# First list of experts head by head, row sums among the second tile's projections, and 15 of the first tile's row sums on VectorE

## The chip, the cores and the metric

The kernel runs on one core of a Trainium2 chip. The metric is the device time of one execution in microseconds. Names: PE is TensorE, PEld its weight loads, DVE VectorE, ACT ScalarE, POOL GpSimd, SP the engine that issues most plain DMAs. All data is float32, so one matrix multiply of the program is two records on TensorE.

## The reference

A trunk of two layers over 256 tokens with D = 1024. Layer 0 mixes tokens by gated linear attention (GLA, chunks of 64), layer 1 by differential attention. After each, a product-key retrieval picks 128 experts per token and adds their rows:

```python
def block(x_blk):                                   # 128 tokens: one tile
    qry = (x_blk @ w_query).reshape(T, 8, 2, 128)
    scores = jnp.einsum('thpd,hpnd->thpn', qry, sub_keys)
    top_s, top_i = lax.top_k(scores, 16)            # per head and half
    cand_s = top_s[:, :, 0, :, None] + top_s[:, :, 1, None, :]
    ...
    best_s, best_pos = lax.top_k(cand_s.reshape(T, 8, 256), 16)
    idx = jnp.take_along_axis(cand_i, best_pos, axis=-1)
    gate = jax.nn.softmax(best_s, axis=-1)
    u, vsel = expert_u[idx], expert_v[idx]
    act = gelu(jnp.einsum('thkd,td->thk', u, x_blk))
    return jnp.einsum('thk,thkd->td', gate * act, vsel)
```

Every token has its own 128 experts, in each of two layers, so 4 x 128 = 512 gathers of 128 rows (u and v side by side, 8 KB) are needed.

## The kernel before

The program writes out the order of each engine by hand. Tokens lie on 128 partitions; there are two token tiles per layer, four "tiles" of 128 picks in all, and one numbering of gathers from 0 to 511 (`ROWS`). For each gather n:

- GpSimd issues an indirect DMA of 1 MB (line 326) into a slot. `homes()` gives the slots: nine for the first 128 gathers (`EARLY`), ten afterwards (`LATE`). The slots work0 to work3 hold the weights of the GLA output projection until the second tile's halves are done, so gathers 5 and 7 wait for `out_done` 3 and 4. A slot that was used before waits for `v_used` of its last gather.
- VectorE makes the dot product of the u half with the normalised token rows (`dot`, line 1370).
- ScalarE makes Gelu, the weight, and a diagonal matrix of the weights (`expert_weights`, lines 874, 879, 888), two or four gathers at a time.
- TensorE multiplies the diagonal by the v half, two 128x512 multiplies that add up in two PSUM banks (`expert_sum`, line 528), and raises `v_used`.

Time is counted in ticks, one for each gather. `at(t)` in an engine's program emits everything of the gather stream that is due before tick t; other work stands between by numbers such as `QUERY_T`, `ADD_T` and `SEARCH`. On TensorE a sum n has the tick `SUM_T[n]`, n + 6 in the first tile.

Ahead of the stream lies the head of the program. Tile by tile it makes GLA's projections (`rows`, line 408; v, r and out, in halves of 512 columns), the GLA output (`gla_out`, lines 457 and 461), its normalisation (`o_rows`, line 1174), transposes (`o_transposes`, 477) and the output projection `rows("out", ...)`. The first tile is finished first: its queries (`query`, line 501, 32 small multiplies for two heads) and scores (516) run inside the second tile's v projection. VectorE then searches the scores of two heads (`search`, lines 1414 to 1474) and raises `listed`; the search is a chain of small steps, each waiting for the last. Only then may gathers 0 to 31 start. The stream's sums begin after `rows("out", 3)`, with the second block's queries.

## Time and profile before

| | |
|---|---|
| median of 3 runs | 1594.83 us (1593.88 to 1595.12) |
| profiled execution | 1594.89 us |
| its span, first to last instruction | 1593.1 us |
| mean granted TensorE clock | 0.965 |
| busy: PE, PEld | 1368.5 us (86%), 678.9 us (43%) |
| busy: DVE, ACT, POOL | 955.3 (60%), 539.8 (34%), 568.1 us (36%) |
| moved by DMA | 619.33 MB, mean 389 GB/s |
| waits of GpSimd's gathers for row sums (line 528) | 819.6 us, 473 times |

Busy time is the union of an engine's instructions; "idle before, releaser" is how long an engine stood before an instruction and what it waited for last. The DMA share is the mean busy share of the core's 16 DMA engines. In the chain of work that ended last, durations are those by which the chain advanced.

### The profile page before, as it was taken

What the parts mean: (1) busy time and instruction counts of PE and PEld (TensorE: products, weight loads), DVE (VectorE), ACT (ScalarE), POOL (GpSimd) and SP (SyncE); (2) the same over time, 40 slices, a digit from 0 to 9 for tenths busy, and PEclk for the clock granted to TensorE, in tenths of its full rate; (3) what the DMA queues carried; (4) which work ended last, traced back from release to release, by engine and by line L of the source; (5) the groups of instructions that cost most, each with busy time, mean ns of one, the idle gap of its engine ahead of it and who ended that gap; (6) DMA issues with size and microseconds to landing.
All of it is one profiled execution on the core that took longest, in us unless ns stands there. A gap on an engine that the chain in (4) does not pass through costs nothing.

```text
span 1593.1 us, 14572 instructions
## 1 busy us (share of the span) xinstructions
PE 1368.5 (86%) x4153; PEld 678.9 (43%) x4153; DVE 955.3 (60%) x2393; ACT 539.8 (34%) x1655; POOL 568.1 (36%) x532
## 2 busy tenths in 40 slices
PE   7899999899876999879998699788899887777776
PEld 6546555445432443334465344343355432332232
DVE  2325767887784434663567766575447787544544
ACT  2321432323223223661423413465232323332322
POOL 1001354443353433443343333244354343333330
PEclk9999999999998999899999899899999999999999
DMA  8316899999999999999999999999999999999995
GB/s 355 140 53 236 323 420 421 421 421 421 421 421 416 422 422 421 419 399 410 421 420 421 415 420 421 412 415 385 423 420 421 421 420 422 422 421 421 422 421 224
DMA packets 84869, 619.33 MB, mean 389 GB/s; under 512 B 10228, under 2 KB 10264, under 8 KB 11192
## 3 DMA queue, kind: packets, MB, share of 16 engines
q0 software_dynamic: 74768, 551.65, 83.7%
q1 hardware_dynamic: 9648, 66.72, 10.3%
q8 instruction: 34, 0.56, 0.1%
q14 instruction: 43, 0.35, 0.1%
q10 hardware_dynamic: 376, 0.05, 0.0%
HBM read 617.34 MB, written 1.05 MB: 388 GB/s over the span
## 4 chain that ended last, share of the span: by engine, by line
PE 44%; DMA 38%; ACT 7%; DVE 7%; issue 3%; POOL 0%; SPq 0%; ACTq 0%; POOLq 0%; DVEq 0%
PE banks L528 27%; DMA arena<-in_peer_uv_dram,hnT 26%; PE banks L552 6%; DMA spare<-in_peer_uv_dram,hnT 5%; PE banks L408 5%; PE banks L673 2%; DVE arena L1370 2%; DMA raw<-in_peer_uv_dram,hnT 2%; DMA rt<-in_diff_lambda_k_dram 2%; DMA work<-in_peer_uv_dram,hnT 2%; PE banks L501 2%; ACT g_e L888 2%; ACT hnT L879 1%; DVE spare L1370 1%; ACT hnT L874 1%
## 5 line engine op out<-in xcount | busy, mean ns | idle before, releaser
L528 PE MATMUL banks<-arena,g_e 128*128 128x512 f32 x1192 | 581.4, 621 | 131.7 <-ACT g_e L888 130.7
L326 POOL DMA_INDIRECT arena<-in_peer_uv_dram,hnT x298 | 323.6, 1086 | 505.1 <-PE banks L528 498.4
L528 PEld LDWEIGHTS banks<-arena,g_e 128*128 128x128 f32 x1192 | 220.1, 196 | 407.4 <-issue 213.7
L1370 DVE CUSTOM_DVE_ANT_0 arena<-arena,hrows 128x1024 f32<-128x1024 f32 x208 | 252.6, 1222 | 151.8 <-DMA arena<-in_peer_uv_dram,hnT 151.8
L874 ACT ACTIVATE hnT<-hnT 128x2 f32<-128x2 f32 (+1 forms) x240 | 48.7, 203 | 694.5 <-DVE hnT L1370 694.4
L528 PE MATMUL banks<-raw,g_e 128*128 128x512 f32 x420 | 203.2, 616 | 33.2 <-ACT g_e L888 29.1
L888 ACT ACTIVATE g_e<-ident,hnT 128x128 f32<-128x128 f32 x512 | 175.6, 393 | 0.0
L326 POOL DMA_INDIRECT raw<-in_peer_uv_dram,hnT x105 | 115.6, 1101 | 161.7 <-PE banks L528 158.9
L1370 DVE CUSTOM_DVE_ANT_0 arena<-arena,banks 128x1024 f32<-128x1024 f32 x90 | 109.6, 1219 | 83.6 <-DMA arena<-in_peer_uv_dram,hnT 83.6
L326 POOL DMA_INDIRECT spare<-in_peer_uv_dram,hnT x53 | 62.0, 1171 | 213.9 <-DVE hnT L1474 133.0
L528 PEld LDWEIGHTS banks<-raw,g_e 128*128 128x128 f32 x420 | 77.6, 196 | 126.8 <-issue 84.7
L879 ACT ACTIVATE hnT<-hnT,arena 128x1 f32<-128x1 f32 x512 | 121.4, 286 | 27.6 <-DVE arena L1486 4.5
L1370 DVE CUSTOM_DVE_ANT_0 raw<-raw,hrows 128x1024 f32<-128x1024 f32 x79 | 96.2, 1222 | 53.3 <-DMA raw<-in_peer_uv_dram,hnT 53.1
L528 PE MATMUL banks<-work,g_e 128*128 128x512 f32 x224 | 110.8, 624 | 19.8 <-ACT g_e L888 19.6
L552 PE MATMUL banks<-arena,work 128*128 128x512 f32 x256 | 125.2, 597 | 0.0
L528 PE MATMUL banks<-spare,g_e 128*128 128x512 f32 x212 | 101.0, 599 | 5.5 <-ACT g_e L888 5.5
L326 POOL DMA_INDIRECT work<-in_peer_uv_dram,hnT x56 | 60.5, 1081 | 107.0 <-PE banks L528 82.6
L1370 DVE CUSTOM_DVE_ANT_0 work<-work,hrows 128x1024 f32<-128x1024 f32 x56 | 68.6, 1225 | 44.3 <-DMA work<-in_peer_uv_dram,hnT 44.1
L501 PEld LDWEIGHTS banks<-arena 128*128 128x128 f32 x512 | 70.4, 191 | 39.9 <-issue 39.9
L673 PEld LDWEIGHTS banks<-work,arena 128*128 128x128 f32 x512 | 70.0, 192 | 37.7 <-issue 37.7
L552 PEld LDWEIGHTS banks<-arena,work 128*128 128x128 f32 x256 | 49.2, 192 | 63.0 <-issue 61.6
L501 PE MATMUL banks<-arena 128*128 128x128 f32 x512 | 71.2, 275 | 0.8 <-issue 0.8
(214 smaller groups left out, 1242.0 us busy)
## 6 DMA issues: line engine op xcount, KB each, us to landing
arena<-in_diff_in_dram SPq DMA_DIRECT2D x24, 1024.0 KB, 9.3
arena<-in_peer_query_dram SPq DMA_DIRECT2D x16, 1024.0 KB, 9.8
arena<-in_gla_in_dram POOLq DMA_DIRECT2D x5, 2048.0 KB, 23.4
arena<-in_peer_query_dram SPq DMA_DIRECT2D x4, 2048.0 KB, 8.0
...
```

The costliest lines, as they stand in the source:

```text
L326: pool.indirect_dma_start(pair(n), None, table, bass.IndirectOffsetOnAxis(ap=places[:, o:o + 1].bitcast(u32), axis=0)).then_inc(S(f"pair_l ...
L408: last = nc.tensor.matmul(dst, hnT[:, m, k, :], w[:, k * 512:(k + 1) * 512], start=(k == 0), stop=(k == KD - 1))
L501: last = nc.tensor.matmul(dst[:, g * P:(g + 1) * P], ar(A_WQ + b * WBLK + k * 512 + g * P, P), ar(A_HN + m * D + k * P, P), start=(k == 0) ...
L528: last = nc.tensor.matmul(bank(2 * (tile % NT) + half), diags[:, n % DIAGS * P:(n % DIAGS + 1) * P], v_row(n)[:, half * 512:(half + 1) * 512],
L552: last = nc.tensor.matmul(dst, x1(X_T, k * P, P), ar(A_HALF[halves % 4] + k % (KD // 2) * 512, 512), start=(k == 0), stop=(k == KD - 1))
L673: last = nc.tensor.matmul(bank(4 + b)[:, g * P:(g + 1) * P], ar(w, P), x1(X_T, k * P, P), start=(k == 0), stop=(k == KD - 1))
L874: A(acts[:, o:o + size], dots[:, o:o + size], ACT.Gelu).then_inc(S("gelu_done"), 1)
L879: A(weights[:, o:o + 1], acts[:, o:o + 1], ACT.Copy, scale=ar(A_GG + o, 1)).then_inc(S("weighted"), 1)
L888: A(diags[:, n % DIAGS * P:(n % DIAGS + 1) * P], ident[:], ACT.Copy, scale=weights[:, o:o + 1]).then_inc(S("diag_ready"), 1)
L1370: V.tensor_tensor_reduce(out=u_row(n), in0=u_row(n), in1=normed, scale=1.0, scalar=0.0, op0=ALU.mult, op1=ALU.add, accum_out=dots[:, o:o + ...
```

## The change

Four things are done together.

The first list is made head by head. The first block's 32 query multiplies are split in two halves of 16, each with its own copy, two score multiplies and copy; `first_search(j)` searches one head, and raises `first_listed` or `listed`. GpSimd starts gathers 0 to 15 on `first_listed`. The third state update of GLA, `gla_state(2)`, stands between the two searches.

The first ten gathers use five slots twice (`FIRST`), the four work slots come after. So gathers 5 to 9 wait for the row sums 0 to 4, gathers 10 and 11 for `out_done` 3, gathers 12 and 13 for `out_done` 4.

The row sums 0 to 10 stand inside the second tile's block of queries and its output projection. For that the transposes of the second tile use other banks, and the diagonals and weights of the first gathers stand ahead of the block's copy on ScalarE. The ticks of the searches, additions and queries that follow are moved.

Fifteen of the first tile's rows (14, 22, ... 126) are left out of the diagonals and sums, and added by one three-operand instruction each on VectorE into the residual rows; their slots wait for `v_added`.

```diff
-SEARCH = [0, 6, 28, 50, 66, 84, 100, 112] + [t + SEARCH_T + PAIR_T * b for t in BASE for b in range(LISTS)]
+SEARCH = [0, 11, 30, 52, 66, 84, 100, 112] + [t + SEARCH_T + PAIR_T * b for t in BASE for b in range(LISTS)]
-GATE_LAG, SETTLE_FIRST = 4, 8
-ADD_T, HN2_T = (8, 10), 12
-QUERY_T, QUERY_TICKS = {2: 10, 3: 22, 4: 38, 5: 56, 6: 74, 7: 90}, 14
-TURN2_T = 16
+GATE_LAG, SETTLE_FIRST = 4, 4
+SUMS_T, OUT2_T = 6, 9
+ADD_T, HN2_T = (14, 18), 20
+QUERY_T, QUERY_TICKS = {2: 17, 3: 25, 4: 40, 5: 57, 6: 74, 7: 90}, 14
+TURN2_T = 23
...
 ROW = 2 * D
-EARLY = ("spare", "raw0", "raw1", 6144, 4096, "work0", "work1", "work2", "work3")
+FIRST = ("spare", "raw0", "raw1", 6144, 4096)
+EARLY = ("work0", "work1", "work2", "work3", "spare", "raw0", "raw1", 6144, 4096)
 LATE = (8192, 10240, 12288, 14336, 20480, "spare", "raw0", "raw1", 6144, 4096)
...
-        at = EARLY[n % len(EARLY)] if n < SLOTS else LATE[(n - SLOTS) % len(LATE)]
+        if n < 2 * len(FIRST):
+            at = FIRST[n % len(FIRST)]
+        elif n < SLOTS:
+            at = EARLY[(n - 2 * len(FIRST)) % len(EARLY)]
+        else:
+            at = LATE[(n - SLOTS) % len(LATE)]
         home.append(at)
 HOME, TURNS, BEFORE = homes()
+ADDED = [n for n in range(14, SLOTS) if n % 8 == 6]
+SUMMED = [n for n in range(ROWS) if n not in ADDED]
+def summed_to(n):
+    return sum(k <= n for k in SUMMED)
+def added_to(n):
+    return sum(k <= n for k in ADDED)
...
-                if n % LIST == 0:
+                if n == 0:
+                    pool.wait_ge(S("first_listed"), 1)
+                elif n == TOPK:
+                    pool.wait_ge(S("listed"), 1)
+                elif n % LIST == 0:
                     pool.wait_ge(S("listed"), n // LIST + 1)
-                if n == EARLY.index(4096):
+                if n == FIRST.index(4096):
                     pool.wait_ge(S("kv_done"), 3)
-                if n == EARLY.index("work0"):
+                if n == 2 * len(FIRST) + EARLY.index("work0"):
                     pool.wait_ge(S("out_done"), 3)
-                if n == EARLY.index("work2"):
+                if n == 2 * len(FIRST) + EARLY.index("work2"):
                     pool.wait_ge(S("out_done"), 4)
                 if n == SLOTS:
                     pool.wait_ge(S("scores_done"), 4 * NT)
-                if BEFORE[n] >= 0:
-                    pool.wait_ge(S("v_used"), BEFORE[n] + 1)
+                if BEFORE[n] in ADDED:
+                    pool.wait_ge(S("v_added"), added_to(BEFORE[n]))
+                elif BEFORE[n] >= 0:
+                    pool.wait_ge(S("v_used"), summed_to(BEFORE[n]))
...
+                    if paced is not None:
+                        at(paced + (k + 1) / 2)
...
-                if m:
-                    pe.wait_ge(S("states_ready"), 3)
-                else:
+                if m == 0:
...
+                        if n == 1:
+                            at(SUMS_T + 3 * (KD * g + k + 1) / (4 * KD))
...
                 tile = n // SLOTS
                 if n % SLOTS == 0 and tile >= NT:
                     pe.wait_ge(S("h_updated"), 2 * (tile - NT + 1))
-                pe.wait_ge(S("diag_ready"), n + 1)
+                if n == 0:
+                    pe.wait_ge(S("states_ready"), 3)
+                pe.wait_ge(S("diag_ready"), summed_to(n))
                 wait_landed(pe, n)
+                slot = (summed_to(n) - 1) % DIAGS
...
+                    if summed not in ADDED:
+                        expert_sum(summed)
...
+            def first_query(half):
+                pe.wait_ge(S("wq_loaded0"), 16)
+                pe.wait_ge(S("hn2T_ready"), 2)
+                dst = bank(unit_bank("query", 0))
+                for g in (2 * half, 2 * half + 1):
+                    for k in range(KD):
+                        last = nc.tensor.matmul(dst[:, g * P:(g + 1) * P], ar(A_WQ + k * 512 + g * P, P),
+                                                ar(A_HN + k * P, P), start=(k == 0), stop=(k == KD - 1))
+                last.then_inc(S(("query0_half_done", "query_done")[half]), 1)
+            def first_scores(half):
+                pe.wait_ge(S(("query0_half_out", "query_out")[half]), 1)
+                if half == 0:
+                    pe.wait_ge(S("keys_loaded"), 16)
+                dst = bank(unit_bank("scores", 0))
+                for g in (2 * half, 2 * half + 1):
+                    last = nc.tensor.matmul(dst[:, g * P:(g + 1) * P], ar(A_QRY + g * P, P),
+                                            ar(A_KEYT + g * P, P), start=True, stop=True)
+                last.then_inc(S(("scores0_half_done", "scores_done")[half]), 1)
+            def first_head():
                 hn2_transposes(0)
-                query(0, 0)
+                unit("query", 0)
+                first_query(0)
+            def second_head():
+                unit("scores", 0)
+                first_scores(0)
+                first_query(1)
...
-            rows("v", 3, {0: lambda: gla_kv(1), 3: first_query, 4: lambda: scores(0, 0)})
+            rows("v", 3, {0: lambda: gla_kv(1), 3: first_head, 4: second_head, 5: lambda: first_scores(1)})
...
-            rows("out", 2)
-            rows("out", 3)
+            rows("out", 2, paced=OUT2_T)
+            rows("out", 3, paced=OUT2_T + KD // 2)
...
+            def first_query_out(half):
+                act.wait_ge(S(("query0_half_done", "query_done")[half]), 1)
+                A(ar(A_QRY + half * 256, 256), bank(unit_bank("query", 0))[:, half * 256:(half + 1) * 256], ACT.Copy
+                  ).then_inc(S(("query0_half_out", "query_out")[half]), 1)
...
+                    if n in ADDED:
+                        continue
+                    o, turn = n % PICKS, summed_to(n) - 1
...
-            query_out(0)
-            scores_out(0)
+            first_query_out(0)
+            first_scores_out(0)
+            first_query_out(1)
+            first_scores_out(1)
             v_out(3)
             act.preload_act_table(ACT.Silu)
             r_out(2)
             r_out(3)
+            at(1)
             o_squares(1)
             o_root(1)
+            at(SUMS_T + 2)
             query_out(1)
+            at(SUMS_T + 3)
...
+            def added(n):
+                if added_to(n) > 1:
+                    dve.wait_ge(S("v_added"), added_to(n) - 1)
+                dve.wait_ge(S("weighted"), n + 1)
+                o = n % PICKS
+                V.scalar_tensor_tensor(out=h[:, 0, :], in0=v_row(n), scalar=weights[:, o:o + 1], in1=h[:, 0, :],
+                                       op0=ALU.mult, op1=ALU.add).then_inc(S("v_added"), 1)
...
+                    for n in ADDED:
+                        if SUM_T[n] == ticks:
+                            added(n)
...
+            def first_search(j):
+                sc, cand, e = scores_of(0), ar(A_CAND, 256), ar(A_EQ, 256)
+                dve.wait_ge(S(("scores0_half_out", "scores_out")[j]), 1)
...
+                two_rounds((2 * j, 2 * j + 1), lambda i: sc[:, i * NK:(i + 1) * NK], A_TS, A_TI)
+                ts, tif = A_TS + 2 * j * TOPK, A_TIF + 2 * j * TOPK
+                step(V.tensor_copy(ar(tif, 2 * TOPK), ar(A_TI + 2 * j * TOPK, 2 * TOPK).bitcast(u32)))
+                step(V.tensor_tensor(cand.rearrange("p (a b) -> p a b", a=TOPK),
+                                     ar(ts, TOPK).unsqueeze(2).broadcast_to([P, TOPK, TOPK]),
+                                     ar(ts + TOPK, TOPK).unsqueeze(1).broadcast_to([P, TOPK, TOPK]), ALU.add))
+                ordered()
+                two_rounds((j,), lambda i: cand, A_BS, A_BP)
+                c = j * TOPK
+                bs, bp = A_BS + c, A_BP + c
+                last = V.tensor_tensor(ar(A_GG + c, TOPK), ar(bs, TOPK), ar(bs, 1).broadcast_to([P, TOPK]), ALU.subtract)
...
+                V.tensor_tensor(places[:, c:c + TOPK].bitcast(i32), ar(A_IJ, TOPK), ar(A_IJ + TOPK, TOPK),
+                                ALU.add).then_inc(S(("first_listed", "listed")[j]), 1)
...
-                dve.wait_ge(S("v_used"), (tile + 1) * SLOTS)
+                dve.wait_ge(S("v_used"), summed_to((tile + 1) * SLOTS - 1))
+                if tile == 0 and ADDED:
+                    dve.wait_ge(S("v_added"), len(ADDED))
...
-            search(0, 0)
+            first_search(0)
             gla_state(2)
+            first_search(1)
+            at(SUMS_T)
             o_rows(1)
             search(0, 1)
```

TensorE from the end of the second tile's r projection on, before. L408 with arena is the projection, L501 a query block, L477 transposes, L516 scores, L408 with work the output projection, L528 row sums (two multiplies for each row):

```order
L408 MATMUL banks<-arena,hnT 128x512 x2
L501 MATMUL banks<-arena 128x128 x32
L477 MATMUL banks<-ident,arena 128x128 x8
L516 MATMUL banks<-arena 128x128 x4
L408 MATMUL banks<-work,hnT 128x512 x16
L528 MATMUL banks<-spare,g_e 128x512 x2
L528 MATMUL banks<-raw,g_e 128x512 x4
L528 MATMUL banks<-arena,g_e 128x512 x2
```

And in the changed kernel (L434 projection, L528 query block, L502 transposes, L541 scores, L556 row sums):

```order
L434 MATMUL banks<-arena,hnT 128x512 x2
L528 MATMUL banks<-arena 128x128 x10
L556 MATMUL banks<-spare,g_e 128x512 x2
L528 MATMUL banks<-arena 128x128 x11
L556 MATMUL banks<-raw,g_e 128x512 x2
L528 MATMUL banks<-arena 128x128 x10
L556 MATMUL banks<-raw,g_e 128x512 x2
L528 MATMUL banks<-arena 128x128
L502 MATMUL banks<-ident,arena 128x128 x8
L541 MATMUL banks<-arena 128x128 x4
L434 MATMUL banks<-work,hnT 128x512
L556 MATMUL banks<-arena,g_e 128x512 x2
```

Sums 0 to 2 now stand inside the query block, and sum 3 is the first of eight inside the output projection, which stood in one piece of 16.

ScalarE after the second tile's r projection, before. L765 are copies out of PSUM, L825 the squares for GLA's norm, L831, L864 and L865 table loads, L838 the scaled transposes:

```order
L765 ACTIVATE arena<-banks 128x512 [waits r_done] x2
L825 ACTIVATE arena,stat<-banks 128x256 [waits gla_o_done]
L825 ACTIVATE arena,stat<-banks 128x256 x3
L831 ACT_TABLE_LOAD
L737 ACTIVATE stat<-stat 128x4 [waits mean_ready]
L765 ACTIVATE arena<-banks 128x512 [waits query_done,scores_done]
L838 ACTIVATE hnT<-banks,gains 128x128 [waits o_transposed] x8
L765 ACTIVATE arena<-banks 128x512 [waits scores_done]
L864 ACT_TABLE_LOAD
```

And changed (L822 copies, L892 squares, L932 the gate's exponential, L933 and L898 table loads, L942 Gelu with its load, L947 weights):

```order
L822 ACTIVATE arena<-banks 128x512 [waits r_done] x2
L932 ACT_TABLE_LOAD
L932 ACTIVATE arena<-arena 128x32 [waits gate_args]
L933 ACT_TABLE_LOAD
L892 ACTIVATE arena,stat<-banks 128x256 [waits gla_o_done]
L892 ACTIVATE arena,stat<-banks 128x256 x3
L898 ACT_TABLE_LOAD
L794 ACTIVATE stat<-stat 128x4 [waits mean_ready]
L942 ACT_TABLE_LOAD
L942 ACTIVATE hnT<-hnT 128x2 [waits u_dotted]
L947 ACTIVATE hnT<-hnT,arena 128x1 [waits gelu_done,settled]
```

The gate's exponential with its table load, and the Gelu load behind it, moved ahead of the squares; Gelu and weights of the first gathers moved ahead of the copy of query block 1.

GpSimd from gather 4 on, before:

```order
L326 DMA arena<-in_peer_uv_dram,hnT 128x2048 [waits kv_done]
L326 DMA work<-in_peer_uv_dram,hnT 128x2048 [waits out_done]
L326 DMA work<-in_peer_uv_dram,hnT 128x2048
L326 DMA work<-in_peer_uv_dram,hnT 128x2048 [waits out_done]
L326 DMA work<-in_peer_uv_dram,hnT 128x2048
L326 DMA spare<-in_peer_uv_dram,hnT 128x2048 [waits v_used]
```

And changed:

```order
L350 DMA arena<-in_peer_uv_dram,hnT 128x2048 [waits kv_done]
L350 DMA spare<-in_peer_uv_dram,hnT 128x2048 [waits v_used]
L350 DMA raw<-in_peer_uv_dram,hnT 128x2048 [waits v_used] x2
L350 DMA arena<-in_peer_uv_dram,hnT 128x2048 [waits v_used] x2
L350 DMA work<-in_peer_uv_dram,hnT 128x2048 [waits out_done]
L350 DMA work<-in_peer_uv_dram,hnT 128x2048
L350 DMA work<-in_peer_uv_dram,hnT 128x2048 [waits out_done]
L350 DMA work<-in_peer_uv_dram,hnT 128x2048
```

The work slots moved from gathers 5 to 8 to gathers 10 to 13, behind five gathers that wait for row sums.

## Rows read from the trace of the kernel before

**Rows 1.** The page: mean busy share of the DMA engines in 40 slices, in tenths.

```profile
DMA  8316899999999999999999999999999999999995
```

**Rows 2.** Windows. Columns: stretch and length in us, busy time of each engine, clock, DMA share, GB/s.

```profile
134.00:144.95 10.95, 10.76 (x29) 5.12 (x28) 10.40 (x32) 0.60 (x1) 0.00 (x0) 1.00 0.70 268
144.95:164.60 19.65, 18.26 (x114) 12.93 (x115) 7.10 (x22) 7.74 (x22) 4.78 (x5) 1.00 0.99 401
164.60:180.00 15.40, 15.40 (x37) 6.84 (x36) 10.87 (x43) 5.46 (x18) 5.55 (x5) 1.00 0.49 169
180.00:480.00 300.00, 269.59 (x919) 142.74 (x917) 238.30 (x652) 93.60 (x318) 136.16 (x123) 0.98 1.01 421
180.00:1560.00 1380.00, 1185.69 (x3487) 572.36 (x3485) 872.25 (x2138) 479.13 (x1526) 550.49 (x502) 0.96 1.01 418
```

**Rows 3.** Timeline of GpSimd: start, us, instruction [idle before, releaser].

```profile
144.95 0.99 POOL L326 DMA_INDIRECT spare<-in_peer_uv_dram,hnT  x1 [132.96 <-DVE hnT L1474]
...
150.01 0.94 POOL L326 DMA_INDIRECT arena<-in_peer_uv_dram,hnT  x1 [0.30 <-issue]
169.34 1.42 POOL L326 DMA_INDIRECT work<-in_peer_uv_dram,hnT  x1 [18.39 <-PE banks L408]
...
176.20 1.32 POOL L326 DMA_INDIRECT work<-in_peer_uv_dram,hnT  x1 [4.20 <-PE banks L408]
```

**Rows 4.** The chain that ended last, 150 to 200 us: start, us, what.

```profile
151.23 1.91 PE banks L408 x4
153.15 7.14 PE banks L501 x64
...
162.19 13.73 PE banks L408 x32
...
196.81 3.44 PE banks L528 x8
```

**Rows 5.** Timeline of TensorE, 118 to 147 us.

```profile
118.82 7.38 PE L501 MATMUL banks<-arena 128*128 128x128 f32 x64 [0.83 <-issue]
...
146.34 0.67 PE L457 MATMUL banks<-arena 128*128 128x256 f32 x2 [1.58 <-issue]
```

**Rows 6.** Timeline of VectorE, 128 to 158 us.

```profile
128.78 0.88 DVE L1414 MAX8 arena<-arena 128x8 f32<-128x128 f32 x4 [8.49 <-ACT arena L765]
...
144.49 0.19 DVE L1474 TENSOR_TENSOR hnT<-arena 128x32 int32<-128x32 f32 x1
144.59 1.65 DVE L1161 SCALAR_TENSOR_TENSOR arena<-arena,stat,banks 128x256 f32<-128x256 f32 x4
...
157.69 1.66 DVE L1174 SCALAR_TENSOR_TENSOR arena<-banks,stat,arena 128x256 f32<-128x256 f32 x4
```

**Rows 7.** Timeline of ScalarE, 153 to 172 us.

```profile
153.18 0.60 ACT L765 ACTIVATE arena<-banks 128x512 f32<-128x512 f32 x1 [12.94 <-PE banks L408]
...
155.26 1.28 ACT L831 ACT_TABLE_LOAD   x1
...
163.56 1.28 ACT L864 ACT_TABLE_LOAD   x1
164.85 0.23 ACT L864 ACTIVATE arena<-arena 128x32 f32<-128x32 f32 x1
165.10 1.28 ACT L865 ACT_TABLE_LOAD   x1
166.40 0.20 ACT L874 ACTIVATE hnT<-hnT 128x2 f32<-128x2 f32 x1
171.11 0.48 ACT L879 ACTIVATE hnT<-hnT,arena 128x1 f32<-128x1 f32 x2 [4.51 <-DVE arena L1486]
171.50 0.69 ACT L888 ACTIVATE g_e<-ident,hnT 128x128 f32<-128x128 f32 x2
```

**Rows 8.** Timeline of VectorE: dot products that wait for a gather.

```profile
175.49 1.23 DVE L1370 CUSTOM_DVE_ANT_0 work<-work,hrows 128x1024 f32<-128x1024 f32 x1 [3.63 <-DMA work<-in_peer_uv_dram,hnT]
...
178.61 1.23 DVE L1370 CUSTOM_DVE_ANT_0 work<-work,hrows 128x1024 f32<-128x1024 f32 x1 [0.83 <-DMA work<-in_peer_uv_dram,hnT]
```

**Rows 9.** Source line 1199, the nearest operation to the added one: duration ns min/median/max.

```profile
L1199 DVE SCALAR_TENSOR_TENSOR hrows<-h,stat,hrows x4: 745/748/751, 114.8 to 188.5; 128x512 f32<-128x512 f32 x4
```

66 lines of the change are left out of this document (50 added, 16 removed).

## The prediction

> **What bounds the kernel now.** I read the slices of the page first, then a table by stage, then each engine's own timeline between 118 and 203 us. The DMA line [rows 1] is at 9 from the sixth slice to the last but one: the gathers of expert rows set the pace. One gather fetches 128 rows of 8 KB, 1.0486 MB; at the 421 GB/s of [rows 2] that is 2.49 us, and 512 of them take 1275 us of the 1593.1. From 180 to 480 us the DMA share is 1.01, over 180 to 1560 us 1.01 at 418 GB/s [rows 2]. So what happens after 180 us can be improved only where that share falls, and nearly all that can be won or lost lies before, in transfer time left unused. From 134 to 180 us that is 10.95 x 0.30 + 19.65 x 0.01 + 15.4 x 0.51 = 11.4 us [rows 2]. The hole in it stands in GpSimd's timeline [rows 3]: five gathers are issued from 144.95 to 150.01, the sixth only at 169.34, after 18.39 us of waiting for TensorE, the eighth at 176.20. Those two waits are for the first and second half of the second tile's output projection, whose weights lie in the "work" slots. By 180 us, 10.95 x 268 + 19.65 x 401 + 15.4 x 169 kB = 13.4 MB have come; less two query blocks of 2.1 MB and 1.4 MB left of a third (an estimate), that is about 7.5 gathers.
>
> TensorE is the other party. It is busy 15.40 of the 15.40 us from 164.6 to 180 [rows 2], and its chain runs without a break from 151 us to past 200 [rows 4]. Its units: a 128x512 matrix multiply 13.73 / 16 = 0.86 us; a row sum of two such 1.72 (3.44 for two); a query block of 32 small ones 7.14, so 0.223 each [rows 4].
>
> **The first list.** Before, the first block of queries starts at 118.82 [rows 5] and the search of two heads runs from 128.78 to 144.68 [rows 6], 15.9 us. Now the first 16 of 32 query matmuls (3.6 us) lead to a half copy and two score matmuls, so the search starts 4.3 us earlier, at 124.5 (the 3.6 us of the other queries, and 0.7 for halved scores and copies). One head's search lies between half of 15.9, 8.0, and all of it; rows of half the width halve, while some 20 ordered steps keep their fixed part, so I take 9.1. The first list is ready at 133.6 and the first gather goes out at 133.9, 11.1 us earlier (bounds 4 and 12). The second head's search now stands behind the third state update, which waits for TensorE until about 136.0, and ends at 146.8 instead of 144.7. No one needs it before gather 16. By putting the state update, at 144.59 before [rows 6], ahead, the change also takes away the 1.58 us for which TensorE waited before the second tile's GLA output [rows 5]: query block 1 starts at 153.15 - 1.6 = 151.5.
>
> **Where the stream then stops.** Gathers 0 to 4 and the query blocks keep the DMA busy to about 159.5: from 134, 3 us of the block under way, 12.5 of gathers, 5 of a block, and the last block, issued at 151.6, 5 more. Before, it was busy to about 165. Gathers 5 to 9 now reuse the five first slots, so each needs the row sum of gather n-5; gathers 10 and 11 need the first half of the output projection, 12 and 13 the second. All of these wait for TensorE in its written order, and there the row sums now stand among the projections.
>
> The first sum needs a diagonal from ScalarE. With the 1.6 us, the last silu copy starts at 151.6 (153.18 before [rows 7]) and takes 0.6. Behind it now stand: an exponential table load 1.28, the exponential 0.23, a Gelu load 1.28 (the steps of [rows 7] at 163.56 to 166.38, which stood behind the projection's transposes before), so the squares of the second tile begin at 155.0; they take 1.5 (from the copy's end to the square-root load at 155.26); square-root load and root 1.5, to 158.0; another Gelu load 1.28; Gelu, weight and diagonal, 1.1 (the rows from 171.11 on [rows 7]). The first diagonal is ready at 160.4. TensorE reaches its place after ten of the 32 query matmuls, at 151.5 + 2.2 = 153.8, and stands for 6.6 us; the whole of block 1 and everything after it stands behind. VectorE's normalisation rows come 1.2 us later than at 157.69 [rows 6], which TensorE doesn't feel.
>
> Then, by TensorE's rows and its written order: sum 0 to 162.1, eleven matmuls, sum 1 to 166.3, ten, sum 2 to 170.3; the last matmul, transposes and scores 0.2 + 1.9 (the 1.9 between 160.29 and 162.19 [rows 4]), to 172.4. Output half 0, 6.9 us, has four sums in it, 6.9: done at 186.1. Output half 1 has another four, done at 199.9; its last sum takes gather 10, issued at 186.3, with its partner 11 in use at 195.6 (on an idle queue the first of two was used 6.15 us after its issue at 169.34, the second 9.27 [rows 3, 8]); diagonal at 197.7, a wait of 0.3. So 200.2. The same by balance: 175.92, where the projection ended before [rows 4], - 1.6 + 6.6 + 11 x 1.72 + 0.3 = 200.1.
>
> Gathers now: 5 at 162.3, 6 at 166.5, 7 at 170.5, 8 at 175.0, 9 at 178.4, 10 and 11 at 186.3 and 187.9, 12 at 200.2. Each of these goes to an empty queue. From 12 on slots are free (14 to 18 have theirs by 196, 19 and 20 by 204), issues are 1.27 us apart (four steps from 144.95 to 150.01), and the DMA is full from about 202.
>
> **The sum.** Before, the DMA is full from the issue of gather 7, 176.20 [rows 3]. Now from that of gather 12, at 200.2. That is 24.0 us later with five more gathers behind it: 24.0 - 5 x 2.49 = 11.6 us lost. A second count: by 202.0, 12 gathers have come; before, 7.5 + 22 x 421 / 1048.6 = 16.3. The 4.3 are 10.8 us. I take 11.4. The profiled execution of before took 1594.89 us, 1.8 us outside its span; with 11.4 it is 1606.3. The median shown is 0.06 less: 1606.2.
>
> **The fifteen rows on VectorE.** TensorE is relieved of 15 x 1.72 = 25.8 us, all of it after gather 14, and there DMA, not TensorE, is full [rows 2]: worth 0 at the end. The added instruction (1024 wide, two inputs in memory) isn't in the trace; between a dot product of that width, 1.22 [rows 8], and two of the 512-wide three-operand form, 1.50 [rows 9]. I take 1.45, 22 us. VectorE idles 300 - 238.3 = 61.7 us between 180 and 480 [rows 2], so it fits beside, with 40 left. The queue behind it: gather 23 waits for the first such sum, which stands behind the second tile's normalised rows. By the same steps that is about 222 us, and what has been issued lasts until 202 + 11 x 2.49 = 229.6; 5 us in hand with 1.8 from issue to first bytes. If this cover went, each added sum could cost up to 3 us once, until the ring has filled again: 0 taken, +5 the bound. Below nothing it can't go, as a share of 1.01 leaves nothing to fill until 480. The moved query times and second search (tick 11 instead of 6) are counted in ticks of gathers, so they follow the stream: 0.
>
> **A page against a row.** Loading a table took 1.28 us in the trace, and the exponential began at 164.85, as soon as it ended [rows 7]. The Trainium skill (ScalarE: Activation LUTs, What ACT_TABLE_LOAD costs) puts 2.66 us on each switch, with a drain of 1.38. The row shows no such drain between load and use. By the page's figure the four switches ahead of the first diagonal would be an estimated 5.5 us longer, and the time 1611.7.
>
> **Rivals.** (1) TensorE doesn't stand at the first sum, because the diagonal comes before 153.8. For it: only table loads and small operations are in the way. Against: four loads in written order. Then gather 12 goes out 6.6 us earlier: +4.8, 1599.6. 8 in 100. (2) Faster: the ring of five slots turns over while the projections run, and the early start is kept. Place: the issue of gather 12, which must come before 176.2 + 12.45 = 188.65, so TensorE must end the projection 11.6 us before my time; that takes sums hidden in its pauses. All of the 11.1 us kept gives 1583.7. For it: five pairs land before 155 and wait. Against it: [rows 4] leaves no pause between 151 and 200 to hide a sum in. 7 in 100. (3) The two shifts cancel within 3 us: 1594.8; 3 in 100. (4) Each of the four table switches costs 1.4 us more than its row shows: the stall is 12.1 us, 1611.8; 3 in 100. (5) A second hole after 202, because sums, additions and VectorE's search don't free the slots in time while the queue is short: 1.5 to 5 us more, 1609 to 1611; 10 in 100. (6) That gathers don't start earlier at all, the list being late: their five transfers then slide back by up to 11 us into time that is empty now, the first diagonal is still last to come, and the time is as forecast; it is inside the first case.
>
> **How the numbers follow.** The forecast has 69 in 100, itself from 1603 to 1609 (two counts 0.8 apart, one more or less us in the stall, landing times). The range takes in rival 1's lower price with a little room, and rivals 4 and 5: 1598 to 1613. About 0.2% (3 us) is what can be told from no change here. Faster 0.07, within 0.03, slower 0.90.
>
> **What would show it.** In the changed profile: first gather at about 134; TensorE idle 5 to 8 us before the first 128x512 row sum, released by ScalarE, at about 160; the sixth gather at 162, the eleventh at 186, the thirteenth at 200, each with a wait for TensorE before it; DMA share near 0.4 from 160 to 200 and 1.01 from 204 to 480; everything from tile 2 on later by the same 11 to 12 us. It is wrong if the thirteenth gather goes out before 189, if the DMA share falls again between 204 and 300, or if the shift seen at 480 is not the one seen at the end.

## The result and the profile after

The changed kernel took **1608.68 us** (median of 4 runs, 1606.82 to 1610.24), the kernel before 1594.36 us beside it (4 runs, 1593.33 to 1595.12): ratio 1.0090, interval 1.0072 to 1.0107, so 14.3 us slower. The forecast was 1606.2, slower, with 1603 to 1609 as its own range and 1598 to 1613 with the rivals. The profiled execution took 1606.82 us, its span 1605.0.

From the page of the changed kernel: the share of the DMA engines in 40 slices of 40 us, and what they moved.

```profile
DMA  8317599999999999999999999999999999999995
GB/s 354 136 53 288 183 395 421 421 421 421 421 420 422 421 421 422 414 405 412 420 421 421 418 406 421 421 420 381 423 421 421 420 422 421 422 421 422 421 422 218
```

Against [rows 1] only the digits of the fourth and fifth slices differ. In GB/s, 288, 183 and 395 stand in slices four to six where the page of before has 236, 323 and 420. The stream starts earlier and then has a hole. The table by stage shows it closely (window, its length, busy time of PE, PEld, DVE, ACT and POOL with counts, granted clock, DMA share, GB/s):

```profile
134.00:144.95 10.95, 10.95 (x33) 4.73 (x33) 10.30 (x41) 0.60 (x1) 3.60 (x4) 1.00 1.00 397
144.95:164.60 19.65, 12.81 (x63) 8.18 (x64) 9.07 (x24) 10.28 (x25) 0.94 (x1) 0.83 0.71 290
164.60:180.00 15.40, 15.40 (x65) 9.09 (x64) 5.63 (x18) 5.57 (x20) 3.75 (x4) 1.00 0.75 265
180.00:202.00 22.00, 21.76 (x62) 10.33 (x61) 9.12 (x31) 2.57 (x10) 2.97 (x4) 1.00 0.39 143
202.00:220.00 18.00, 11.53 (x49) 7.45 (x48) 11.93 (x33) 5.41 (x11) 9.55 (x9) 0.81 0.98 393
...
202.00:480.00 278.00, 230.97 (x794) 125.99 (x793) 235.80 (x638) 85.45 (x280) 129.91 (x111) 0.92 1.01 419
```

Unused transfer time from 134 to 202 us is 19.65 x 0.29 + 15.4 x 0.25 + 22 x 0.61 = 23.0 us; [rows 2] have 11.4 of it to 180 us and none after, as the share from there is 1.01. The difference is 11.6 us. From 202 us the stream is full again, and the gap stays. Counted in bytes the loss is larger: from 134 to 480 us the kernel before moves 404 GB/s and the changed one 387, which over 346 us is 5.9 MB, or 14.0 us at 421 GB/s. A share of 0.75 went with 265 GB/s here and one of 1.01 with 421, so while few gathers are under way the share makes the unused time look too small.

GpSimd's timeline of the changed kernel shows where the hole is (start, duration, line, operation, and in brackets the idle time ahead and what ended it):

```profile
132.54 0.99 POOL L350 DMA_INDIRECT spare<-in_peer_uv_dram,hnT  x1 [120.58 <-DVE hnT L1614]
...
162.36 0.94 POOL L350 DMA_INDIRECT spare<-in_peer_uv_dram,hnT  x1 [23.84 <-PE banks L556]
...
186.36 0.94 POOL L350 DMA_INDIRECT work<-in_peer_uv_dram,hnT  x1 [6.79 <-PE banks L434]
...
200.60 0.94 POOL L350 DMA_INDIRECT work<-in_peer_uv_dram,hnT  x1 [12.06 <-PE banks L434]
```

The first gather goes out 12.41 us earlier than in [rows 3] (2.0 of it is the earlier head, see below); the sixth waits for the first row sum, the eleventh and the thirteenth for the halves of the output projection. In all 13 gathers are out at 200.60, where 18 were out before (its thirteenth went at 184.45). TensorE's timeline has the cause:

```profile
149.10 2.40 PE L528 MATMUL banks<-arena 128*128 128x128 f32 x20
158.33 3.75 PE L556 MATMUL banks<-spare,g_e 128*128 128x512 f32 x4 [6.84 <-issue]
...
164.39 1.88 PE L556 MATMUL banks<-raw,g_e 128*128 128x512 f32 x4
```

TensorE stands 6.84 us before the first row sum, then works through the block of queries, the projection and eleven row sums, with one more wait of 0.24 us before row sum 10. The first row sum takes 3.75 us, the next nine 1.88 and row sum 10, behind that wait, 1.98. (Rows of one group overlap the next, so in the sum a row sum counts 1.72.)

**Two frames.** Almost everything of this profile stands about 2.0 us earlier than in the profile before already at 117 us, where nothing of the change has acted. The rows at 58 us are eight transposes of GLA's keys; first the kernel before, then the changed one:

```profile
58.31 1.97 PE L420 MATMUL banks<-ident,raw 128*128 128x128 f32 x8 [4.42 <-DVE raw L1139]
```

```profile
57.66 1.09 PE L446 MATMUL banks<-ident,raw 128*128 128x128 f32 x8 [2.94 <-DVE raw L1214]
```

The same eight transposes take 1.97 or 1.09 us and begin 0.65 us apart. In a second profile of the changed kernel itself (a0 below) they take 1.65 us, and the first query multiply stands at 118.51 instead of 116.85 (118.82 in [rows 5]). So the head differs from one execution of the same kernel to the next, and the change has no part in it. In a0, with a head like that of before, the first gather stands at 134.20, the sixth at 164.02, the thirteenth at 202.69. With heads that are nearly equal, gather 128 is issued 14.1 us later than before, the last one 12.9, and the span is 13.8 us longer. So the profile shows 13 to 14 us, the medians 14.3.

### The profile page after: what moved, and what is told of

Read it like the earlier page. It is cut to its first block, busy times and chain, and to the rows that moved or that the text cites. A ratio compares the mean times of both kernels' runs of the same rounds, so it can differ in the third digit from the quotient of the medians.

```text
span 1605.0 us, 14455 instructions
## 1 busy us (share of the span) xinstructions
PE 1352.8 (84%) x4093; PEld 670.6 (42%) x4093; DVE 974.4 (61%) x2422; ACT 539.9 (34%) x1643; POOL 567.0 (35%) x532
## 4 chain that ended last, share of the span: by engine, by line
PE 42%; DMA 38%; DVE 8%; ACT 7%; issue 5%; POOL 1%; ACTq 0%; SPq 0%; POOLq 0%; DVEq 0%
DMA arena<-in_peer_uv_dram,hnT 28%; PE banks L556 25%; PE banks L581 6%; PE banks L434 4%; DMA work<-in_peer_uv_dram,hnT 4%; DMA raw<-in_peer_uv_dram,hnT 3%; DVE arena L1445 2%; PE banks L702 2%; DMA rt<-in_diff_lambda_k_dram 2%; ACT g_e L958 2%; ACT hnT L947 1%; PE banks L528 1%; DVE h L1455 1%; ACT hnT L942 1%; POOL work L350 1%
## 5 line engine op out<-in xcount | busy, mean ns | idle before, releaser
L556 PE MATMUL banks<-arena,g_e 128*128 128x512 f32 x1188 | 578.4, 620 | 129.6 <-ACT g_e L958 129.2
L556 PEld LDWEIGHTS banks<-arena,g_e 128*128 128x128 f32 x1188 | 219.0, 196 | 403.1 <-issue 212.8
L942 ACT ACTIVATE hnT<-hnT 128x2 f32<-128x2 f32 (+1 forms) x240 | 48.8, 203 | 713.3 <-DVE hnT L1445 712.9
L556 PE MATMUL banks<-raw,g_e 128*128 128x512 f32 x416 | 205.1, 624 | 41.2 <-ACT g_e L958 37.3
L958 ACT ACTIVATE g_e<-ident,hnT 128x128 f32<-128x128 f32 x497 | 171.4, 393 | 1.6 <-ACT hnT L947 0.2
L350 POOL DMA_INDIRECT spare<-in_peer_uv_dram,hnT x53 | 57.6, 1087 | 214.3 <-DVE hnT L1614 120.6
L556 PEld LDWEIGHTS banks<-raw,g_e 128*128 128x128 f32 x416 | 77.0, 198 | 133.3 <-issue 78.1
L947 ACT ACTIVATE hnT<-hnT,arena 128x1 f32<-128x1 f32 x512 | 121.3, 286 | 22.6 <-ACT hnT L942 0.4
L556 PE MATMUL banks<-work,g_e 128*128 128x512 f32 x180 | 96.1, 666 | 32.4 <-ACT g_e L958 31.9
L556 PE MATMUL banks<-spare,g_e 128*128 128x512 f32 x204 | 102.5, 627 | 15.5 <-ACT g_e L958 8.7
L1445 DVE CUSTOM_DVE_ANT_0 work<-work,hrows 128x1024 f32<-128x1024 f32 x53 | 64.6, 1219 | 31.7 <-DMA work<-in_peer_uv_dram,hnT 31.7
L528 PEld LDWEIGHTS banks<-arena 128*128 128x128 f32 x448 | 63.7, 196 | 38.2 <-issue 38.2
L702 PE MATMUL banks<-work,arena 128*128 128x128 f32 x512 | 70.8, 275 | 0.0
```

The costliest lines, as they stand in the source:

```text
L350: pool.indirect_dma_start(pair(n), None, table, bass.IndirectOffsetOnAxis(ap=places[:, o:o + 1].bitcast(u32), axis=0)).then_inc(S(f"pair_l ...
L528: last = nc.tensor.matmul(dst[:, g * P:(g + 1) * P], ar(A_WQ + b * WBLK + k * 512 + g * P, P), ar(A_HN + m * D + k * P, P), start=(k == 0) ...
L556: last = nc.tensor.matmul(bank(2 * (tile % NT) + half), diags[:, slot * P:(slot + 1) * P], v_row(n)[:, half * 512:(half + 1) * 512], start ...
L702: last = nc.tensor.matmul(bank(4 + b)[:, g * P:(g + 1) * P], ar(w, P), x1(X_T, k * P, P), start=(k == 0), stop=(k == KD - 1))
L942: A(acts[:, o:o + size], dots[:, o:o + size], ACT.Gelu).then_inc(S("gelu_done"), 1)
L947: A(weights[:, o:o + 1], acts[:, o:o + 1], ACT.Copy, scale=ar(A_GG + o, 1)).then_inc(S("weighted"), 1)
```

## The experiments

Nine kernels were run, each timed in five rounds against the kernel before.

### The first list alone (e1)

Only the head-by-head first list was put into the kernel before: its slots, its written order of row sums and its weights are unchanged.

```diff
-            search(0, 0)
+            first_search(0)
             gla_state(2)
+            first_search(1)
```

> Only the head-by-head first list, with the third GLA state update ahead of the second head's search; slots, row sums and everything later as before. Theory (what counts is when the stream restarts behind the output projection, and with which gather): gathers 0 to 4 go out 12 us earlier, at about 133, and the next one still waits for the projection. The projection ends 1.6 us earlier, because TensorE no longer stands before the second tile's GLA output, so gather 7 goes out at about 174.6 instead of 176.2: 1.6 us faster than before, 1593 (1591 to 1595). Rival (an early start of the gathers is worth its own length): 6 to 12 us faster, 1583 to 1588.

Measured: 1591.8 us (1589.25 to 1593.62), ratio 0.9988, interval 0.9979 to 0.9997. GpSimd's timeline of this kernel:

```profile
134.48 0.99 POOL L330 DMA_INDIRECT spare<-in_peer_uv_dram,hnT  x1 [122.41 <-DVE hnT L1574]
...
167.40 1.41 POOL L330 DMA_INDIRECT work<-in_peer_uv_dram,hnT  x1 [26.95 <-PE banks L412]
...
174.26 1.28 POOL L330 DMA_INDIRECT work<-in_peer_uv_dram,hnT  x1 [4.22 <-PE banks L412]
```

The first gather is 10.5 us earlier, the sixth and the eighth only 1.94 us. GpSimd just waits 26.95 us instead of 18.39 [rows 3]. The medians are 2.0 us apart, as the theory had it (1.6), and far from the rival's 6 to 12. The early start alone is worth nothing, since the sixth gather's slot still holds weights of the projection, which TensorE has to finish; the 1.9 us go with the state update that moved ahead of the second head's search, as TensorE's 1.58 us wait before the GLA output [rows 5] is gone.

### The fifteen rows on VectorE alone (e2), and both parts together (e7)

e2 is the kernel before with only the list `ADDED`, the instruction of line 1455 and their counters; e7 is e1 and e2 together.

```diff
+ADDED = [n for n in range(14, SLOTS) if n % 8 == 6]
...
-                    expert_sum(summed)
+                    if summed not in ADDED:
+                        expert_sum(summed)
```

> Only the 15 rows of the first tile that VectorE adds onto the residual; all else as before. Theory: DMA is full from 180 us on, so 25.8 us taken from TensorE are worth nothing: within 1.5 us of before, DMA share 1.01 from 180 to 480 us. Rival (TensorE's backlog behind the projection bounds the first tile): 3 us or more faster. Second rival (the added operation delays the release of slots): 2 us or more slower, with the share below 1.0 somewhere before 480 us.

Measured: 1592.69 us, ratio 0.9991 (0.9982 to 1.0000). The DMA share over 180 to 480 us stays 1.01, with VectorE at 251.8 busy us of 300 instead of 238.3. Worth nothing that can be told.

> Before with the head-by-head list and the 15 rows on VectorE, that is the changed kernel without its third part, the ring of five slots and the row sums among the projections. Theory: nothing of the loss stays; 2 to 3 us faster than before, 1591 to 1592. Rival (part of the loss is VectorE's): slower than before by 2 us or more.

Measured: 1594.8 us, ratio 0.9997 (0.9989 to 1.0006): as before, 2 to 3 us short of what was expected. Its sixth gather stands 0.64 us earlier than before and its last 1.3 us, with a head about 1.3 us later than e1's in the profile (first query multiply at 120.09 instead of 118.80). A gain of 2 us is near what these comparisons tell apart, so whether e7 keeps it is open. What it does show: none of the 14.3 us comes from these two parts. They stem from the rest of the change, which is the ring of five slots and the row sums among the projections, with the order on ScalarE and the ticks that go with them. No run takes the ring and the order on TensorE apart.

### The three row sums behind the query block (e3)

```diff
-                        if n == 1:
-                            at(SUMS_T + 3 * (KD * g + k + 1) / (4 * KD))
...
             query(0, 1)
+            at(SUMS_T + 3)
             o_transposes(1)
```

> The changed kernel, with row sums 0 to 2 behind query block 1 instead of inside it, so TensorE has the whole block (7.1 us) to do while the first diagonal is made. Theory: the stall of 6.84 us shrinks to under 2 us, and the first sum, which took 3.75 us at a lower clock behind the stall, takes 1.72. Gather 12 goes out at about 193 instead of 200.6. 6 to 8.5 us faster than the changed kernel, that is 5 to 8 us slower than before: 1600 to 1602. Rival (the stall is harmless, because the gathers that wait behind it would be late anyway): within 2 us of the changed kernel, 1607 to 1610.

Measured: 1604.49 us (1602.65 to 1605.73), ratio 1.0067 (1.0053 to 1.0080), 4.2 us below the changed kernel where 6 to 8.5 were expected. TensorE's timeline of this kernel:

```profile
150.78 7.31 PE L526 MATMUL banks<-arena 128*128 128x128 f32 x64
160.01 2.38 PE L554 MATMUL banks<-spare,g_e 128*128 128x512 f32 x4 [1.92 <-issue]
162.18 4.91 PE L554 MATMUL banks<-raw,g_e 128*128 128x512 f32 x8
166.93 1.04 PE L502 MATMUL banks<-ident,arena 128*128 128x128 f32 x8
```

and its stage from 158 to 164 us (columns as above):

```profile
158.00:164.00 6.00, 4.08 (x8) 1.74 (x8) 5.41 (x12) 3.61 (x12) 1.34 (x1) 0.78 0.26 112
```

The pause shrinks from 6.84 to 1.92 us and gather 12 moves from 202.69 (a0, same head) to 197.30, 5.4 us. But the three sums take 6.92 us (160.01 to 166.93), 1.8 more than three times 1.72, at a granted clock of 0.78 in that stage. Here a pause of 1.92 us was followed by the slower clock, and these 1.8 us are most of what the gain falls short by (gather 12 was expected 7.6 us earlier). It is not so after every short pause, as e8 shows below. So the pause counts at its full length (4.9 us less of it gave 5.4 in the trace and 4.2 in the medians), and the larger part of the 14.3 us stands without it.

### Both heads in one list (e4)

```diff
-                if n == 0:
-                    pool.wait_ge(S("first_listed"), 1)
-                elif n == TOPK:
-                    pool.wait_ge(S("listed"), 1)
-                elif n % LIST == 0:
+                if n % LIST == 0:
```

> The changed kernel, but gathers 0 to 15 wait for the second head's list too, so they start at about 145.5, near the 144.95 of before, instead of 132.5. Theory: gathers 0 to 4 land by about 162 in both; the first diagonal comes from ScalarE's table loads, and the wait on gather 0 or 1 (in use at 152.0 before the first diagonal at 157.8) pushes it by at most 2 us. So within 0 to 3 us slower than the changed kernel, 1608 to 1612. Rival (the early start brings gain that the rest of the change loses): 8 to 12 us slower than the changed kernel, 1617 to 1621.

Measured: 1610.31 us (1609.40 to 1612.01), ratio 1.0105 (1.0089 to 1.0120): 1.4 to 1.6 us above the changed kernel. The first gather and gather 12 of this kernel:

```profile
145.56 0.99 POOL L346 DMA_INDIRECT spare<-in_peer_uv_dram,hnT  x1 [133.49 <-DVE hnT L1610]
...
202.85 0.94 POOL L346 DMA_INDIRECT work<-in_peer_uv_dram,hnT  x1 [12.38 <-PE banks L430]
```

Its first query multiply stands at 116.85, as in the changed kernel's first profile, so it is compared with that one. The first five gathers start 13.0 us later than with the list head by head, the pause is 7.88 instead of 6.84 us, and gather 12 goes 2.25 us later (202.85 against 200.60). This agrees with the theory (0 to 3 us): 13 us of early start in front of a full stop are worth some 2 us.

### The changed kernel again (a0), and with the wait kept busy (e5)

a0 is the changed kernel itself, for a profile beside e5 on the same chip. e5 has 28 multiplies of the identity by itself in front of the first row sum, so that TensorE works through most of its wait. They go into the bank that this sum then starts anew, so nothing of them is used.

```diff
                 if n == 0:
                     pe.wait_ge(S("states_ready"), 3)
+                    for j in range(FILLERS):
+                        nc.tensor.matmul(bank(0)[:, 0:P], ident[:], ident[:], start=True, stop=True)
```

> The changed kernel once more, as the companion of e5 on one chip. Both theories: 13 to 15 us slower than before, as already measured (1.009).

> The changed kernel with 28 small matrix multiplies (128x128, 0.22 us each, 6.2 us) ahead of the first row sum, into the bank that this sum overwrites; they compute nothing that is used. TensorE is busy through its wait of 6.84 us. Theory (the pause costs its length and then a slower clock): the diagonal comes when it came, so the pause stays, but the first sum takes 1.7 us instead of 3.75, all behind it comes 1.9 us earlier, and the time is 1.5 to 2.3 us below the changed kernel. Rival (the long first sum is a late arrival of its second operand, not the clock): it stays at 3.75 us and the time is the same within 0.7 us.

Measured: a0 1608.89 us (1606.28 to 1609.79), e5 1608.46 us (1605.96 to 1609.10). TensorE's timeline in a0:

```profile
160.00 3.75 PE L556 MATMUL banks<-spare,g_e 128*128 128x512 f32 x4 [6.84 <-issue]
163.54 2.78 PE L528 MATMUL banks<-arena 128*128 128x128 f32 x22
```

and a0's stage from 158 to 164 us (columns as above):

```profile
158.00:164.00 6.00, 4.00 (x7) 1.97 (x8) 5.41 (x12) 3.35 (x11) 0.00 (x0) 0.51 0.38 160
```

The same two views of e5, the timeline first:

```profile
153.08 6.42 PE L554 MATMUL banks<-ident 128*128 128x128 f32 x56
160.03 1.98 PE L559 MATMUL banks<-spare,g_e 128*128 128x512 f32 x4 [0.54 <-ACT g_e L961]
```

```profile
158.00:164.00 6.00, 5.46 (x38) 4.31 (x37) 5.47 (x13) 3.44 (x11) 0.94 (x1) 1.00 0.36 135
```

The sum begins at the same time (160.00 and 160.03) and takes 3.75 us at a granted clock of 0.51, the lower of the two levels, or 1.98 us at 1.00. The sixth gather stands at 162.29 instead of 164.02, the thirteenth at 200.46 instead of 202.69. So the slower clock after the pause costs 1.8 us, later 2.2, and keeping TensorE busy takes it away: shown in the trace. The two profiled executions agree with that (1605.96 and 1608.73 us, 2.8 apart). In the medians of five only 0.4 us is left, inside both spreads, where 1.5 to 2.3 was expected; by the medians the rival's time (within 0.7) fits, though its reason, a first sum that stays at 3.75 us, does not. What the gain is worth in the time is open: the spread of each kernel's five runs (3.1 and 3.5 us) and the forms of the head (2 us) are larger than it.

### The projection first, the sums behind (e6)

Built on the kernel before, with its nine slots in one ring, so that gathers 5 to 8 go to the work slots and wait for the projection alone, not for row sums. The first list and the rows on VectorE of the change are kept, and rows 1 to 5 are added by VectorE too. The second tile's GLA output moves ahead, behind the first multiply of the last r projection. The projection's halves stand ahead of query block 1, and every row sum behind them. The diff is against the kernel before:

```diff
+ADDED = [1, 2, 3, 4, 5] + [n for n in range(14, SLOTS) if n % 8 == 6]
...
-            rows("r", 3, {5: lambda: gla_out(1)})
-            query(0, 1)
+            rows("r", 3, {0: lambda: gla_out(1)})
             o_transposes(1)
-            scores(0, 1)
             rows("out", 2)
             rows("out", 3)
+            at(7)
+            query(0, 1)
+            scores(0, 1)
```

> Before, with the head-by-head list and four things that follow from the theory: the second tile's GLA output stands after the first multiply of the last r projection, the output projection stands ahead of query block 1, the slots are given out as before (work slots for gathers 5 to 8), and rows 1 to 5 are added by VectorE beside the 15 others, so that the slots of the first gathers come free without TensorE. Theory (the restart of the stream behind the projection sets the end): gather 5 at about 161, gather 7 at about 168 instead of 176.2, and no second hole: 7 to 9 us faster than before, 1585 to 1588. Rival (TensorE, with the query block put off, can't free slots fast enough, so a hole opens later): DMA share below 0.95 somewhere from 180 to 260 us, within 3 us of before.

Measured: 1591.53 us (1590.61 to 1594.37), ratio 0.9985 (0.9976 to 0.9994). Faster than both kernels, but 3.5 us below before instead of the 7 to 9 expected. Its GpSimd, and its stage from 180 to 202 us:

```profile
160.08 0.93 POOL L344 DMA_INDIRECT work<-in_peer_uv_dram,hnT  x1 [20.15 <-PE banks L426]
...
181.58 0.94 POOL L344 DMA_INDIRECT work<-in_peer_uv_dram,hnT  x1 [3.96 <-DVE h L1449]
190.29 0.94 POOL L344 DMA_INDIRECT work<-in_peer_uv_dram,hnT  x1 [7.77 <-PE banks L547]
```

```profile
180.00:202.00 22.00, 16.56 (x71) 10.32 (x70) 21.49 (x73) 8.36 (x27) 5.70 (x5) 0.84 0.91 348
```

The sixth gather is 9.26 us earlier than before, but the sixteenth, at 190.29, only 3.1, the twentieth 1.0. The share of 0.91 is the later hole that the rival had named as its sign; the time lies between theory and rival. The sixteenth gather needs the slot of row 6, whose sum is late. TensorE's timeline of the same kernel, then ScalarE's (table load, root, table load, diagonal):

```profile
186.23 3.78 PE L547 MATMUL banks<-work,g_e 128*128 128x512 f32 x4 [5.44 <-ACT g_e L952]
```

```profile
179.13 1.28 ACT L786 ACT_TABLE_LOAD   x1
183.60 0.20 ACT L786 ACTIVATE stat<-stat 128x1 f32<-128x1 f32 x1 [3.19 <-DVE stat L1140]
183.82 1.28 ACT L936 ACT_TABLE_LOAD   x1
...
185.79 0.68 ACT L952 ACTIVATE g_e<-ident,hnT 128x128 f32<-128x128 f32 x2
```

Row 6's diagonal stands on ScalarE behind the root of the second tile's normalisation, and that root waits 3.19 us for VectorE, which has an added row, a part of the second search and a dot product ahead of it. This is the same mistake as in the change, one stage later: a diagonal behind work that is not urgent. e8 tests it.

### The normalisation four ticks later (e8)

e8 is e6 with the second tile's normalisation four ticks later on every engine and the second search three. The diff is against e6:

```diff
-SEARCH = [0, 11, 30, 52, 66, 84, 100, 112] + ...
+SEARCH = [0, 14, 31, 52, 66, 84, 100, 112] + ...
-ADD_T, HN2_T = (8, 10), 12
-QUERY_T, QUERY_TICKS = {2: 11, 3: 22, ...}, 14
-TURN2_T = 16
+ADD_T, HN2_T = (8, 10), 16
+QUERY_T, QUERY_TICKS = {2: 12, 3: 24, ...}, 14
+TURN2_T = 20
...
-            at(ADD_T[1] + 1)
+            at(HN2_T - 1)
             squares2(1)
```

> The variant with the projection first (e6) ran at 1591.5, 3.5 us under the kernel before, where 8 to 9 us had been expected: its sixteenth gather came at 190.3, because the diagonal of row 6 stood on ScalarE behind the second tile's squares and root, and that root behind a dot product and a search on VectorE. Here the normalisation of the second tile (squares, root, scaling of its rows, transposes and the fourth query) is moved 4 ticks later on every engine, and the second search of the first tile 3 ticks, so that rows 6 and 7 get dot products, weights and diagonals first. Theory (the hole at 180 to 202 is the normalisation in front of row 6): the sixteenth gather at 181 to 185, DMA share of 180 to 202 from 0.91 to at least 0.97, the shift of the gathers from about -1 (twentieth) to -6 or -8, and 1586 to 1589 us at the end. Rival (the ring's depth sets it, or the same hole opens a few rows later because the normalisation has to be done somewhere): the twentieth to thirtieth gather no more than 2 us earlier than in the kernel before, DMA share of 202 to 240 below 0.97, and 1590 to 1594 us. A third way, slower: the fourth query is now late for its scores and the second list late for the 33rd gather, which then shows a wait on VectorE of several us and 1596 or more.

Measured: 1586.43 us (1585.43 to 1589.56, 6 runs) beside 1594.0 for the kernel before: ratio 0.9957, interval 0.9943 to 0.9971, 7.6 us faster than before and some 22 faster than the change. The timelines of TensorE, ScalarE and GpSimd of this kernel, in this order:

```profile
153.02 13.90 PE L426 MATMUL banks<-work,hnT 128*128 128x512 f32 x32
...
179.33 1.99 PE L547 MATMUL banks<-work,g_e 128*128 128x512 f32 x4
...
204.28 3.70 PE L547 MATMUL banks<-work,g_e 128*128 128x512 f32 x8 [2.78 <-ACT g_e L952]
```

```profile
178.89 0.68 ACT L952 ACTIVATE g_e<-ident,hnT 128x128 f32<-128x128 f32 x2
```

```profile
160.32 0.94 POOL L344 DMA_INDIRECT work<-in_peer_uv_dram,hnT  x1 [20.14 <-PE banks L426]
...
181.59 0.94 POOL L344 DMA_INDIRECT work<-in_peer_uv_dram,hnT  x1 [3.15 <-PE banks L547]
```

and by stage:

```profile
134.00:180.00 46.00, 44.16 (x188) 25.33 (x187) 31.57 (x79) 16.48 (x42) 16.53 (x15) 1.00 0.93 369
180.00:202.00 22.00, 21.51 (x94) 12.74 (x92) 20.61 (x69) 10.38 (x27) 11.08 (x9) 1.00 1.02 425
```

The diagonal is ready 6.9 us earlier than in e6, the sum stands right behind it at 179.33, the sixteenth gather goes at 181.59 (expected 181 to 185), and the share of 180 to 202 us is 1.02. The shift against before is 8.8 us at the twentieth gather and 9.1 at the last, more than the 6 to 8 expected. The theory of this step held, in its order of events and in its time (1586 to 1589); the rival's later hole did not come (share of 202 to 240 us 1.01). The third way, a late list for the 33rd gather, did not come either, though the 33rd shows part of the gain gone for a moment (4.9 us) before it returns (10.4 at the 65th).

The last row of TensorE is a second reading on the clock: a pause of 2.78 us, and yet the two row sums behind it take 3.70 us, where two without a pause take 3.60. So a pause longer than that of e3 was not followed by the slower clock here.

## Why the prediction was right, and where a step was off

**What bounds the kernel.** Right. From 202 us on the share is 1.01, so what was lost by then was kept. e2 and e7 support it from the other side: 25.8 us less work for TensorE after gather 14 moves nothing.

**The first list.** One head's search took 9.7 us (122.48 to 132.26) where 9.1 was taken; the first gather stands at 134.20 in the frame of before, forecast 133.9. That the early start is worth nothing by itself was said of rival 6 and is what e1 shows; e4 puts it at some 2 us in the changed kernel. The 1.6 us taken off TensorE's wait by the state update came too (1.9 in e1).

**The pause.** Forecast 6.6 us, released by ScalarE at 160.4; measured 6.84, first sum at 160.00 in a0. The row names "issue" and not ScalarE, but in that first profile ScalarE's two diagonals started at 157.83 and took 0.69 together, and the sum began at 158.33, when one of the two could be done.

**The term that was mis-sized.** The working went on from the pause with "sum 0 to 162.1", 1.72 us for the first row sum, at full clock. It took 3.54 until the next instruction (160.00 to 163.54 in a0), 1.8 more. This is the term of the sum that was furthest off: the stall was priced by its length and not by the granted clock behind it, and the sum has nothing for that clock. The profile before had pauses too, but the prediction did not look at what the clock did after one. The stages of the changed kernel:

```profile
140.00:150.00 10.00, 10.00 (x44) 4.74 (x43) 6.00 (x20) 0.68 (x2) 0.00 (x0) 1.00 1.01 428
150.00:158.00 8.00, 1.49 (x14) 1.30 (x12) 3.78 (x14) 7.81 (x18) 0.00 (x0) 0.82 0.99 422
158.00:164.00 6.00, 5.67 (x23) 3.64 (x24) 3.83 (x8) 1.79 (x7) 0.94 (x1) 0.67 0.05 16
```

The granted clock is 1.00 while TensorE works, 0.82 over the eight microseconds in which it is busy for 1.49, 0.67 over the next six. The Trainium skill (TensorE: Matmul & The Clock Gate, Part 1: The HAM clock gate) says that 1.2 GHz is the default and that activity releases the 2.4 GHz; the trace agrees, by 0.51 after a pause in a0 and 1.00 in e5, where the wait was filled. This spoke against the change and was not weighed in the prediction. A pause does not bring the slower clock each time, though: e8's 2.78 us did not, nor did 2.55 us in the changed kernel itself, whose next row sum took 1.99 us:

```profile
453.33 1.99 PE L556 MATMUL banks<-raw,g_e 128*128 128x512 f32 x4 [2.55 <-ACT g_e L958]
```

**The sum put together again.** In a0, whose head is 0.3 us from that of the profile before, the steps stand against the forecast so: first sum begins at 160.00 (160.4), its end 163.54 (162.1), projection starts at 173.96 (172.4), eleventh gather 188.13 (186.3), thirteenth 202.69 (200.2). The 2.5 us come in at three places: 1.8 in the first sum, 0.3 in the wait before row sum 10 (0.56 instead of 0.3 forecast), the rest in tenths between, with the early start of the first sum against them. By the prediction's own way 202.69 - 176.20 - 5 x 2.49 = 14.0 us are lost, where 11.6 was worked out and 11.4 taken; the medians have 14.3. By parts: eleven row sums in front of the projection's end 18.9, pause 6.8, slower clock 1.8, wait 0.6, less 1.9 for the state update and 12.4 for five gathers more that are behind it: 13.8. The single largest term is the eleven row sums that stand ahead of the projection's end. Its size is counted from rows and was not measured by a run of its own. e6 and e8, which take the sums out from there, fit it (in e8 the projection runs as one piece of 13.90 us and the sixth gather goes out at 160.32), but they change the slots, the place of the GLA output and five more rows as well.

**A coincidence to beware of.** In the first profile of the changed kernel nearly every forecast time is met within 0.4 us: 162.36 for 162.3, 166.55 for 166.5, 170.50 for 170.5, 175.20 for 175.0, 178.63 for 178.4, 186.36 for 186.3, 200.60 for 200.2. That head was 2.0 us early and the first sum 1.8 us slow, and these cancel. a0, with the head of before, shows the same gathers at 164.02, 168.32, 172.27, 176.97, 180.41, 188.13 and 202.69. So the order of events is as forecast, and that the times were met so closely there is luck.

**The fifteen rows on VectorE.** Right at 0. The added instruction took 1.28 us, below the 1.45 taken and inside 1.22 to 1.50. From the page of the changed kernel:

```profile
L1455 DVE SCALAR_TENSOR_TENSOR h<-work,hnT,h 128x1024 f32<-128x1024 f32 x7 | 9.0, 1281 | 0.0
```

Gather 23, the first to wait for such an addition, stands at 222.46 with 0.89 us of waiting, forecast 222 (in a0 at 224.75 with 1.54).

**The rivals.** Rival 1 (no pause) and rival 2 (the early start kept) fell on the pause itself and on the sixth gather at 162.36; e8 shows how near another order comes to rival 2's outcome (1586.4 us, where rival 2 had 1583.7). Rival 3, two shifts that cancel, fell on the time. Rival 4, a switch of tables that costs more than its row, fell as well: the loads on ScalarE ahead of the first diagonal are rows of 1.28 us with the user right behind.

```profile
149.91 1.28 ACT L932 ACT_TABLE_LOAD   x1
151.21 0.23 ACT L932 ACTIVATE arena<-arena 128x32 f32<-128x32 f32 x1
...
155.85 1.28 ACT L942 ACT_TABLE_LOAD   x1
157.15 0.20 ACT L942 ACTIVATE hnT<-hnT 128x2 f32<-128x2 f32 x1
```

From the end of the load to the exponential is 0.02 us, to the Gelu 0.02 us. The Trainium skill (ScalarE: Activation LUTs, What ACT_TABLE_LOAD costs) puts 2.66 us on a switch with 1.38 of drain in it; this trace does not agree in four switches, and the measurement decides. Rival 5, a second hole after 202 us, came only as a trace: TensorE stood 6.47 us more at 211.86 us and again had a first sum of 3.78 us, yet the DMA share of 202 to 220 is 0.98, and from 204 to 300 us it is 1.01 in both profiles of this kernel.

```profile
211.86 3.78 PE L556 MATMUL banks<-work,g_e 128*128 128x512 f32 x4 [6.47 <-ACT g_e L958]
```

**The signs.** The share of 160 to 200 us was forecast near 0.4 and is 0.52; that of 204 to 480 is 1.01 as forecast. The shift seen at 480 us should have been the one at the end, and is not to the letter: gather 128, issued at about that time, is 12.5 us later than before and the last one 11.0, in a0 14.1 and 12.9. Between them the shift goes up and down (in a0 12.8 at gather 256, 14.3 at 479), so this is no steady gain of the stream. The cause is open.
